# A gated delta rule on raw keys, with the small blocks of its inverse inverted on VectorE

## The chip, the cores and the metric

The kernel runs on the 8 cores of one Trainium2 chip. Every core computes the output for 128 of the 1024 tokens and runs the same program on inputs laid out for it. The time of an execution is that of the slowest core, in microseconds (us).

## The reference

One layer of a decoder: a mixer of three parallel branches and an MLP. The change lies in one branch, the gated DeltaNet (4 heads of 128, chunks of 64 tokens). Its core, shortened:

```python
qh = l2_norm(heads(q)) * GDN_DK ** -0.5          # q, k, v after conv and silu
kh = l2_norm(heads(k))
g = jnp.cumsum(g_per_token, axis=-1)             # within a chunk
decay = jnp.where(incl, jnp.exp(jnp.where(incl, diff, 0.0)), 0.0)
k_beta = k * beta[..., None]
a_strict = jnp.where(strict, einsum('bhnid,bhnjd->bhnij', k_beta, k) * decay, 0.0)
t_inv = triangular_solve(a_strict + eye, eye, lower=True)
u = t_inv @ (v * beta)
w = t_inv @ (k_beta * exp(g))
attn = einsum('bhnid,bhnjd->bhnij', q, k) * decay
k_dec = k * exp(g_last - g)
def step(state, xs):
    v_new = u_c - w_c @ state
    o = (q_c * exp(g_c)) @ state + attn_c @ v_new
    state = state * exp(gl_c) + k_dec_c.T @ v_new
    return state, o
o = rms_norm(o, norm_g) * silu(z)
```

## The kernel before, in words

The program has four stages, with a barrier of the compute engines between them: projection, delta rule, attention, late (output projection and MLP). Each engine has one hand-written order of instructions for each stage (`sp_delta`, `pool_delta`, `act_delta`, `dve_delta`, `pe_delta` for the delta stage) and waits on semaphores; `Steps` counts the named steps of a pair on one semaphore (GP of TensorE, GA of ScalarE, GV of VectorE).

The delta stage takes the 8 tiles of 128 tokens in 4 pairs, the tiles A and B of a pair side by side (`ab`). All 4 heads of a tile lie in one instruction on VectorE and ScalarE, and in four products on TensorE. For a pair TensorE turns k and v of both tiles to tokens on partitions (step `tok`). VectorE scales k in four ways (kn, kb, kbg, kd) and v (vb). TensorE turns kn and kb back (`tr`), broadcasts the sums of g by a product with ones and forms the grams of keys (`gram`). VectorE and ScalarE make the decayed matrix from them (DT, then AC, the two 64x64 diagonal blocks, and AT). The inverse is built by doubling: ZC starts from blocks of 2 (L898, on VectorE), and for each level of LV = 1 to 6 TensorE does a product `y`, a product `z` and a turn `t`, with copies by ScalarE (X, Y) and masks and subtractions by VectorE (U, ZC) between. Then u and w (`uw`), and the scan over the two tiles: `ws` (w times the state S), vnew, `st` (kd times vnew), S. The last tile (OWN) is the core's own; its q is turned, scaled and used as well.

Between these steps TensorE does filler: 672 slices (`pe_slice`, one 128x128 by 512 product each, L665) of the projection for the other branches, 36 of them in the stage before and 636 spread over the steps by the weights FILL. 48 slices make a piece of weights. SP loads a piece (`load_pieces`, when the buffer two pieces back is split), GpSimd splits it in a high and a low part (`split_pieces`, when the piece two back is used), ScalarE moves each finished half to staging (`act_halves`), and SP stores staging to DRAM. SP is one queue in program order (the part left out loads skT and svraw, 2 MB each):

```python
for piece in range(NST + 2):
    if piece < NST:
        load_pieces(sp, P_STAGED + piece, P_STAGED + piece + 1)
    if piece == NST - 2:
        GP.wait(sp, PAIRS - 1, "tokB")
        ...
    if piece >= 2:
        sp.wait_ge(half_evac, 2 * q + 2)      # q = piece - 2
        sp.dma_start(staged[q], staging[q % 2][:])
```

skT and svraw take the place of cT, the transposed k and v, in SBUF.

Of the kernel before, what the change touches and what calls it, by code (L numbers as in the profile page):

```python
# [17 lines left out]
P = 128  # L18
# [3 lines left out]
TB = T // P  # L22
# [39 lines left out]
G_SECTIONS = (("tri", P), ("dneg", P), ("ones", P), ("eye", HALF)) + tuple((f"l{i}", HALF) for i in range(6))  # L62
# [4 lines left out]
def gdn_constants():  # L67

    i = np.arange(P)
    row, col = i[:, None], i[None, :]  # L70
    f = lambda m: m.astype(np.float32)
    gdn = [f(row <= col), np.where(row <= col, 0.0, NEG).astype(np.float32), np.ones((P, P), np.float32)]
    row, col = row % HALF, col[:, 0:HALF]
    gdn.append(f(row == col))
    for level in range(6):
# [57 lines left out]
def build(nc, A, out):  # L133
    ctx = ExitStack()
    with ctx:
# [184 lines left out]
        beta, graw, gcs, dgl, eg, ekd, skb, skbg, skd, egl, sp_a, sp_b, sp_c = (  # L320
            s4(280 + 32 * i) for i in range(13))
        rk_all = scal(760, 36)
# [191 lines left out]
        def act_gates(act):  # L514
# [11 lines left out]
            nc.scalar.activation(rk_all, PS[:, 5, 0:36], ACT.Sqrt, bias=eps_t).then_inc(gs_a, 1)  # L526
# [19 lines left out]
        def dve_proj(dve):  # L546
# [24 lines left out]
            dstep(nc.vector.reciprocal(rk_all, rk_all))  # L571
            dstep(nc.vector.tensor_scalar(rq, rq, float(GD) ** -0.5, None, ALU.mult))
            dstep(nc.vector.tensor_tensor(skb, rk, beta, ALU.mult))
            dstep(nc.vector.tensor_tensor(skbg, skb, eg, ALU.mult))
            dstep(nc.vector.tensor_tensor(skd, rk, ekd, ALU.mult))
# [26 lines left out]
        tile_slots = {}  # L602
        SLOTS = ("kn", "kb", "kbg", "kd", "vb", "knT", "kbT", "DT", "trig", "AT", "Z")
        for i, n in enumerate(SLOTS):
            tile_slots[n] = [at(f"{n}{ab}", 134.25 + 22 * ab + 2 * i, [GH, P]) for ab in range(2)]
        kn, kb, kbg, kd, vb, knT, kbT, DT, trigs, AT, Z = (tile_slots[n] for n in SLOTS)
        trig, uu, wT = trigs, DT, kbT

        def compact(n, first):
            return [at(f"{n}{ab}", 134.25 + 22 * ab + 2 * SLOTS.index(first[0]) + first[1], [GH, HALF]) for ab in range(2)]  # L610
        Y, ZC, U, AC, X = (compact(n, first) for n, first in (("Y", ("kn", 0)), ("ZC", ("kn", 1)), ("U", ("kb", 0)),
                                                              ("AC", ("kb", 1)), ("X", ("knT", 0))))
        S, vnew = at("S", 178.25, [GH, P]), at("vnew", 180.25, [GH, P])
        qT, attnT = at("qT", 182.25, [GH, P]), at("attnT", 184.25, [GH, P])
        qn, qS = AT[1], AT[1]
# [3 lines left out]

        PAIRS = TB // 2  # L620
        LV = range(1, 7)
# [6 lines left out]
        SCAN = [n + ab for ab in "AB" for n in ("ws", "st")]  # L628
        PE_STEPS = both("tok", "tr", "gram", "xz", *levels, "uw") + SCAN
        GP = Steps(sem("gdn_pe"), PE_STEPS)  # L630
        GA = Steps(sem("gdn_act"), both("trs", "exp", "x0") +
                   [n for l in LV for n in both(f"y{l}", f"x{l}")][:-2] + both("w"))
        GV = Steps(sem("gdn_dve"), [n + ab for ab in "AB" for n in ("scaled", "trig")] +
                   [n + ab for ab in "AB" for n in ("dm", "dg")] +
                   [n + ab for ab in "AB" for n in ("at", "u0", "z0", "u1")] +
                   [n for l in LV for n in both(f"u{l + 1}", f"z{l}") if n[0] == "z" or l + 1 < LV[-1]] + both("u") +
                   [n + ab for ab in "AB" for n in ("v", "sd", "s")])
        qS_read, own_attn, oi_done, qe_done = (sem(n) for n in ("qS_read", "own_attn", "oi_done", "qe_done"))
# [9 lines left out]
        slices_after = [FIRST_SLICES + round(sum(weights[:i + 1]) * (SLICES - FIRST_SLICES) / sum(weights))  # L648
                        for i in range(len(weights))]

        def slices_before(step):
            return slices_after[step - 1] if step else FIRST_SLICES
# [28 lines left out]
        sb_in, neg_in = sem("sb_in"), sem("neg_in")  # L681

        def sp_delta(sp):
            sp.dma_start(sneg[:], A["c_sb"]).then_inc(neg_in, 16)
            for piece in range(NST + 2):
                if piece < NST:
                    load_pieces(sp, P_STAGED + piece, P_STAGED + piece + 1)
                if piece == NST - 2:
# [4 lines left out]
                    for dst, s in ((skT, S_SK), (svraw, S_SV)):  # L693
                        sp.dma_start(dst[:], staged[s:s + 4].rearrange("m p t -> p m t")).then_inc(sb_in, 16)
                if piece >= 2:
                    q = piece - 2
                    sp.wait_ge(half_evac, 2 * q + 2)
                    sp.dma_start(staged[q], staging[q % 2][:]).then_inc(stored[q % 2], 16)
# [6 lines left out]
        def pe_delta(pe):  # L705
            for q in range(PAIRS):
                def step(name, ins):
                    GP.done(ins)
                    i = q * len(PE_STEPS) + PE_STEPS.index(name)
# [1171 lines left out]
```

## Time and profile before

| | |
|---|---|
| time, median of 2 runs | 862.94 us (858.46 and 867.42) |
| the profiled execution | 847.17 us, span of its slowest core 845.3 us |
| spans of the 8 cores | 833.0 to 845.3 us |
| busy, slowest core | TensorE 765.4 us (91%), VectorE 463.2 (55%), ScalarE 312.4 (37%), GpSimd 94.0 (11%) |
| chain that ended last | TensorE 81%, VectorE 10%, DMA 4%, ScalarE 2% |

Times of rows are us from the start of the span. PE is TensorE, DVE VectorE, ACT ScalarE, POOL GpSimd, SPq the queue of SyncE. L665 is line 665 of the kernel. "[2.25 <-DVE ZC L898]" is the idle time before an instruction and what ended it. PEclk is the granted clock of TensorE as a share of full speed. Modelled durations of neighbouring matmuls overlap.

### The profile page before, as it was taken

The numbers are of one execution on the slowest core, as the hardware profiler recorded it, in microseconds if no ns is written. First come the engines' busy times: TensorE is split into PE (matmuls) and PEld (weight loads), VectorE is DVE, ScalarE is ACT, GpSimd is POOL, SyncE is SP. The second block draws the span as 40 slices with busy tenths as digits, with TensorE's granted clock in tenths as the row PEclk, the third lists the DMA queues.
The fourth block names the chain that finished last, engine by engine and source line by source line (L and its number), as shares of the span: only waits on it lengthen the run. The fifth ranks groups of instructions, "written<-read, shape, count | busy, mean of one in ns | idle before, by whom it ended". The sixth has DMA issues, their size and how long they took to land.

```text
span 845.3 us, 11772 instructions; the slowest of 8 cores (833.0 to 845.3 us)
## 1 busy us (share of the span) xinstructions
PE 765.4 (91%) x5002; PEld 576.1 (68%) x5002; DVE 463.2 (55%) x624; ACT 312.4 (37%) x430; POOL 94.0 (11%) x56
## 2 busy tenths in 40 slices
PE   2969999998999799989998996969989998689996
PEld 1737888876678567866885683636656676568885
DVE  2322346477235523453264336688577429779885
ACT  4322143243221222123122222445642346657772
POOL 0031223323011110201111000001030000000000
PEclk9969999999799989989997998989989999879999
DMA  8481111002011100111170008552213239959991
GB/s 280 159 285 29 48 51 53 26 26 94 7 51 51 50 23 29 51 50 52 50 249 26 13 39 273 206 199 76 75 50 115 85 101 298 341 196 328 330 362 58
DMA packets 21044, 103.24 MB, mean 122 GB/s; under 512 B 2640, under 2 KB 3072, under 8 KB 14848
## 3 DMA queue, kind: packets, MB, share of 16 engines
q1 hardware_dynamic: 20992, 102.49, 36.2%
q8 instruction: 40, 0.66, 0.3%
q14 instruction: 12, 0.10, 0.0%
HBM read 94.61 MB, written 7.86 MB: 121 GB/s over the span
## 4 chain that ended last, share of the span: by engine, by line
PE 81%; DVE 10%; DMA 4%; ACT 2%; issue 2%; SPq 0%; PEldq 0%; DVEq 0%; PEld 0%
PE PS L665 18%; PE PS L1596 12%; PE PS L244 12%; PE PS L1044 6%; PE PS L718 6%; PE PS L730 3%; PE PS L1318 3%; PE PS L1340 3%; PE PS L723 2%; PE PS L738 2%; PE PS L452 2%; PE PS L1374 2%; DMA own_raw<-in_w_own 1%; PE PS L1326 1%; DVE ZC L898 1%
## 5 line engine op out<-in xcount | busy, mean ns | idle before, releaser
L1582 DVE TENSOR_TENSOR late_lo<-ring,late_hi 128x2048 fp32r<-128x2048 f32 x41 | 93.4, 2289 | 11.2 <-ACT late_hi L1578 11.1
L665 PE MATMUL PS<-hT_hi,w_hi 128*128 128x512 f32 x224 | 97.5, 435 | 0.0
L665 PE MATMUL PS<-hT_lo,w_hi 128*128 128x512 f32 x224 | 96.7, 432 | 0.0
L665 PE MATMUL PS<-hT_hi,w_lo 128*128 128x512 f32 x224 | 96.4, 430 | 0.0
L1578 ACT ACTIVATE late_hi<-ring 128x2048 fp32r<-128x2048 f32 x41 | 78.4, 1916 | 20.0 <-PE PS L1596 12.9
L229 POOL CAST w_hi<-w_raw 128x1024 fp32r<-128x1024 f32 x23 | 24.3, 1055 | 368.0 <-PE PS L665 229.0
L231 POOL TENSOR_TENSOR w_lo<-w_raw,w_hi 128x1024 fp32r<-128x1024 f32 x23 | 58.2, 2533 | 1.8
L1044 PE MATMUL PS<-gate_raw,h_own 128*128 128x512 f32 x96 | 50.4, 653 | 4.6 <-DMA gate_raw<-in_w_own 3.8
L665 PEld LDWEIGHTS PS<-hT_hi,w_hi 128*128 128x128 f32 x224 | 43.4, 194 | 8.4
L665 PEld LDWEIGHTS PS<-hT_hi,w_lo 128*128 128x128 f32 x224 | 43.6, 195 | 8.0
L665 PEld LDWEIGHTS PS<-hT_lo,w_hi 128*128 128x128 f32 x224 | 43.7, 195 | 7.5
L676 ACT ACTIVATE staging<-PS 128x512 f32<-128x512 f32 x28 | 16.7, 596 | 80.9 <-PE PS L665 80.8
L827 ACT ACTIVATE X<-PS 128x256 f32<-128x256 f32 (+1 forms) x48 | 18.3, 383 | 76.4 <-PE PS L745 64.8
L244 PE MATMUL PS<-hT_hi,w_hi 128*128 128x512 f32 x144 | 45.4, 396 | 0.0
L244 PE MATMUL PS<-hT_lo,w_hi 128*128 128x512 f32 x144 | 44.5, 390 | 0.0
L244 PE MATMUL PS<-hT_hi,w_lo 128*128 128x512 f32 x144 | 44.4, 389 | 0.0
L907 DVE TENSOR_TENSOR U<-AC,consts 128x256 f32<-128x256 f32 x32 | 17.2, 544 | 38.7 <-PE PS L738 38.7
L1044 PEld LDWEIGHTS PS<-gate_raw,h_own 128*128 128x128 f32 x96 | 17.4, 200 | 26.3 <-issue 19.8
L541 DVE SCALAR_TENSOR_TENSOR acc<-xpad,small,acc 128x1024 f32<-128x1024 f32 x16 | 34.7, 2169 | 0.6
L539 DVE TENSOR_SCALAR acc<-xpad,small 128x1024 f32<-128x1024 f32 x8 | 6.0, 754 | 51.7 <-ACT xpad L498 51.7
L730 PEld LDWEIGHTS PS<-ZC,Y 64*64 64x64 f32 x640 | 24.9, 151 | 13.2 <-issue 9.1
L498 ACT ACTIVATE xpad<-PS 128x1024 f32<-128x1024 f32 x8 | 8.2, 1026 | 64.2 <-PE PS L244 64.2
(325 smaller groups left out, 1521.8 us busy)
## 6 DMA issues: line engine op xcount, KB each, us to landing
ring<-in_w_own SPq DMA_DIRECT2D x42, 1024.0 KB, 10.2
gate_raw<-in_w_own SPq DMA_DIRECT2D x24, 512.0 KB, 6.3
w_raw<-in_w_ctx SPq DMA_DIRECT2D x23, 512.0 KB, 4.2
own_raw<-in_w_own SPq DMA_DIRECT2D x4, 2048.0 KB, 12.7
staged<-staging SPq DMA_DIRECT2D x14, 512.0 KB, 2.9
xin<-in_x SPq DMA_DIRECT2D x8, 512.0 KB, 5.4
skT<-staged SPq DMA_DIRECT2D x1, 2048.0 KB, 10.6
svraw<-staged SPq DMA_DIRECT2D x1, 2048.0 KB, 16.0
```

Of the source, the lines that this page charges most:

```text
L231: nc.gpsimd.tensor_tensor(w_lo[b][:], w_raw[b][:], w_hi[b][:].bitcast(F32), ALU.subtract).then_inc(w_split, 1)
L244: last = nc.tensor.matmul(PS[:, 2 * b + h, :], w[b][:, k, :], r[:, k, h * 512:(h + 1) * 512], start=(k == 0 and first), stop=(k == KT - 1 ...
L541: dstep(nc.vector.scalar_tensor_tensor(out=a, in0=x[:, base + i:base + i + n], scalar=w(i), in1=a, op0=ALU.mult, op1=ALU.add))
L665: last = nc.tensor.matmul(PS[:, 6 + half, :], w[b][:, k, :], r[:, k, s], start=(n == 0), stop=(n == PER_JOB - 1))
L718: last = nc.tensor.matmul(dst[:, h], lhs[:, h], rhs[:, h], start=True, stop=True)
L730: last = nc.tensor.matmul(dst[r, h, TOP], lhs[r, h], rhs[r, h], start=True, stop=True)
L1044: last = nc.tensor.matmul(PS[:, 6, :], h_own[:, kt, 4:OWNH], gate_raw[i % GRAW][:, k], start=(kt == 0), stop=(kt == KT - 1))
L1318: last = nc.tensor.matmul(pair(0)[:, a:a + w], QT[r, m], keys[r, first * P + a:first * P + a + w], start=True, stop=True)
L1340: last = nc.tensor.matmul(unit_out, pT[u % 2][:, j], vals[:, first + j, ND * g:ND * g + ND], start=(j == 0), stop=(j == n - 1))
L1578: nc.scalar.activation(late_hi[i % NSPLIT][:], ring[i % NRAW][:], ACT.Copy).then_inc(late_high, 1)
L1582: nc.vector.tensor_tensor(late_lo[i % NSPLIT][:], ring[i % NRAW][:], late_hi[i % NSPLIT][:].bitcast(F32), ALU.subtract).then_inc(late_low, 1)
L1596: ins = nc.tensor.matmul(PS[:, bank, :], x[:, k0 + j], half[i % NSPLIT][:, j], start=(first and j == 0 and a), stop=(last and j == SLABS - ...
```

## The change

The keys are no longer normalised first. The grams are formed from cT, the raw transposed keys, and the row norms and beta are put into the matrix as one factor of its rows (kp = beta over the squared norm). v is scaled by the norm (kn). w is not formed: the scan takes the raw keys times the state, scales it by exp(g), subtracts it from the scaled v and applies the inverse once (`cs`, `tu`, `st`). The own tile's output is scaled by q's norm at the end.

The grams and the decayed matrices of all 8 tiles are made ahead of the first pair (points pre0 to pre7, VectorE's `prepare`) and kept (AC, AO). Of each 64x64 block the four 16x16 diagonal blocks are packed into D16 by a mask and a reduction. SP stores them to DRAM and loads them so that each of 128 partitions has one block, 4 tiles at a time; VectorE inverts them there by 15 rank-one steps (`solve`), SP stores the result and loads it back into D16. Levels 1 to 3 then fall away (LV = 4 to 6). The second group of 4 tiles is solved after the scan of the first pair. Filler weights are new. SP's order is written out; staging is stored three pieces behind instead of two, svraw is loaded at piece 13, and skT after all staging, in two halves.

```diff
-        LV = range(1, 7)
+        LV = range(4, 7)
...
-        FILL = {"tokB": 8, "trB": 3, "gramA": 2, "gramB": 8, "xzB": 1} | {n: 4 for n in SCAN}
-        weights = [FILL.get(n, 0.5) for n in PE_STEPS] * PAIRS
+        FILL = {"tokB": 14, "xzB": 6, "y4B": 6, "z4B": 6, "t4B": 6, "y5B": 6, "z5B": 6, "t5B": 6, "y6B": 6, "z6B": 3} | {
+            n: 8 for n in SCAN}
+        weights = [9] * (TB - 1) + [40] + [FILL.get(n, 0.5) for n in PE_STEPS] * PAIRS
...
+            def blocks_in(g):
+                for t in range(GT * g, GT * g + GT):
+                    PV.wait(sp, t // 2, "r" + "AB"[t % 2])
+                    sp.dma_start(blk_in[t], D16[:, t]).then_inc(blk_stored, 16)
+                sp.wait_ge(blk_stored, 16 * GT * (g + 1))
+                if g:
+                    sp.wait_ge(solved, g)
+                for h in range(GH):
+                    sp.dma_start(blA[32 * h:32 * h + 32],
+                                 blk_in[GT * g:GT * g + GT, :, h].rearrange("t (b j) i -> (t b) j i", j=SOLVED)).then_inc(
+                        blk_loaded, 16)
+
+            def blocks_out(g):
+                sp.wait_ge(solved, g + 1)
+                sp.dma_start(blk_out[g], R[:]).then_inc(out_stored, 16)
+                sp.wait_ge(out_stored, 16 * (g + 1))
+                src = blk_out[g].rearrange("(h2 c t p b) j i -> c p (b j) t h2 i", h2=2, c=2, t=GT, p=2)
+                for c in range(2):
+                    for p in range(2):
+                        for h2 in range(2):
+                            sp.dma_start(D16[HB[c], GT * g:GT * g + GT, 2 * h2 + p], src[c, p][:, :, h2]).then_inc(
+                                out_loaded, 16)
+            piece_in(0)
+            piece_in(1)
+            piece_in(2)
+            blocks_in(0)
+            piece_out(0)
+            piece_in(3)
+            blocks_out(0)
+            piece_out(1)
+            piece_in(4)
+            blocks_in(1)
+            piece_out(2)
+            piece_in(5)
+            blocks_out(1)
+            for piece in range(6, NST + 3):
...
+                piece_out(piece - 3)
+            GP.wait(sp, PAIRS - 1, "csB")
+            for m in (0, 2):
+                sp.dma_start(skT[:, m:m + 2], staged[S_SK + m:S_SK + m + 2].rearrange("m p t -> p m t")).then_inc(
+                    sk_in[m // 2], 16)
...
+            for t in range(TB):
...
+                if t >= 2:
+                    PV.wait(pe, t // 2 - 1, "a" + x)
+                turn(bank(ab, 0), gcs[:, t].unsqueeze(2).to_broadcast([P, GH, P]))
+                if t == OWN:
+                    heads(bank(ab, 2), cT[:, 0:GH, s], cq)
+                heads(bank(ab, 1), cT[:, 0:GH, s], cT[:, 0:GH, s]).then_inc(pre_gram, 1)
+                fill(f"pre{t}")
...
+                    step("cs" + x, heads(bank(ab, 1), cT[:, 0:GH, s], S))
+                    GV.wait(pe, q, "u" + x)
+                    step("tu" + x, heads(bank(ab, 0), Z[ab], vb[ab]))
+                    if t < OWN:
+                        GA.wait(pe, q, "v" + x)
+                        step("st" + x, heads(bank(ab, 2), kd[ab], vnew))
...
+                    PV.done(tt(U[ab][:], AC[t][:], mask("d16"), ALU.mult))
+                    PV.wait(dve, q, "m" + x)
+                    PV.done(nc.vector.tensor_reduce(D16[:, t], U[ab][:].rearrange("p h (m i) -> p h i m", i=SOLVED), AX_X, ALU.add))
+
+            def solve(g):
+                if g:
+                    dve.wait_ge(out_stored, 16 * g)
...
+                dve.wait_ge(blk_loaded, 16 * GH * (g + 1))
+                for j in range(SOLVED - 1):
+                    n, w = j + 1, SOLVED - 1 - j
+                    prod = outer[:, 0:n, 0:w]
+                    dstep(tt(prod, blA[:, j:j + 1, j + 1:SOLVED].to_broadcast([P, n, w]),
+                             R[:, 0:n, j:j + 1].to_broadcast([P, n, w]), ALU.mult))
+                    ins = tt(R[:, 0:n, j + 1:SOLVED], R[:, 0:n, j + 1:SOLVED], prod, ALU.subtract)
...
+            for q in range(PAIRS - 1):
+                prepare(q)
+            solve(0)
+            prepare(PAIRS - 1)
+            for q in range(PAIRS):
+                levels_of(q)
+                scan(q)
+                if q == 0:
+                    solve(1)
...
+            pe.wait_ge(sk_in[m // 2], 16)
```

## Rows read from the trace of the kernel before

**Rows 1.** Delta stage: length, busy PE, PEld, DVE, ACT, POOL, then PEclk, DMA, GB/s

```profile
186.16:505.00 318.84, 304.80 (x2652) 233.91 (x2652) 139.28 (x279) 73.45 (x159) 41.62 (x24) 0.94 0.16 54
```

**Rows 2.** Groups by line, TensorE: busy, mean ns, idle before and its releaser

```profile
L745 PE MATMUL PS<-ident,ZC 128*128 128x128 f32 x80 | 16.8, 295 | 13.6 <-DVE ZC L898 13.6
```

**Rows 3.** Timeline of TensorE in one level, first pair (start us, us)

```profile
227.14 0.46 PE L738 MATMUL PS<-X,U 64*64 64x64 f32 x16
...
232.23 0.46 PE L738 MATMUL PS<-X,U 64*64 64x64 f32 x16
```

**Rows 4.** Timeline of TensorE around turns and grams, third pair

```profile
352.95 0.60 PE L723 MATMUL PS<-ident,kn 128*128 128x128 f32 x4
353.38 0.60 PE L723 MATMUL PS<-ident,kb 128*128 128x128 f32 x4
...
356.77 1.02 PE L765 MATMUL PS<-trig,consts 128*128 128x512 f32 x2
357.63 1.05 PE L718 MATMUL PS<-kbT,knT 128*128 128x128 f32 x8
358.44 0.48 PE L665 MATMUL PS<-hT_hi,w_hi 128*128 128x512 f32 x1
```

**Rows 5.** The chain of work that ended last: eleven filler slices

```profile
252.98 2.51 PE PS L665 x11
```

**Rows 6.** Timeline of TensorE, third pair: the wait for a ZC

```profile
369.54 0.44 PE L745 MATMUL PS<-ident,ZC 128*128 128x128 f32 x2 [2.25 <-DVE ZC L898]
```

**Rows 7.** The same columns, the stretch after that wait

```profile
372.00:376.00 4.00, 4.00 (x47) 2.67 (x49) 0.85 (x2) 0.38 (x1) 0.00 (x0) 0.50 0.02 4
```

**Rows 8.** Groups by line and shape: VectorE in the first two pairs

```profile
L892 DVE TENSOR_TENSOR AC<-PS,DT 64x256 f32<-64x256 f32 x8 | 3.3, 418 | 0.1
...
L885 DVE TENSOR_TENSOR DT<-DT,small 128x512 f32<-128x512 f32 x4 | 2.8, 692 | 0.1
...
L902 DVE TENSOR_TENSOR U<-AC,consts 128x256 f32<-128x256 f32 x4 | 1.7, 426 | 0.1
```

**Rows 9.** Groups by line and shape: a strided reduction, attention stage

```profile
L1269 DVE TENSOR_REDUCE P<-sc 128x126 f32<-128x504 f32 x1 | 1.0, 1024 | 0.0
```

**Rows 10.** Timeline of VectorE: small dependent steps ahead of the delta stage

```profile
185.64 0.19 DVE L574 TENSOR_TENSOR small<-small 128x32 f32<-128x32 f32 x1
185.86 0.19 DVE L575 TENSOR_TENSOR small<-small 128x32 f32<-128x32 f32 x1
```

**Rows 11.** Timeline of all engines, first pair: GpSimd's split and VectorE

```profile
208.35 2.60 POOL L231 TENSOR_TENSOR w_lo<-w_raw,w_hi 128x1024 fp32r<-128x1024 f32 x1
208.79 3.21 DVE L898 TENSOR_TENSOR ZC<-consts,U 64x128 f32<-64x128 f32 x4
```

**Rows 12.** DMA issues: count, KB each, median us from issue to landing

```profile
w_raw<-in_w_ctx SPq DMA_DIRECT2D x23, 512.0 KB, 4.2
...
staged<-staging SPq DMA_DIRECT2D x14, 512.0 KB, 2.9
...
skT<-staged SPq DMA_DIRECT2D x1, 2048.0 KB, 10.6
...
small<-in_gdn_a_log SPq DMA_DIRECT2D x1, 2.0 KB, 19.0
small<-in_gdn_dt_bias SPq DMA_DIRECT2D x1, 2.0 KB, 18.7
```

**Rows 13.** Timeline of SP's queue: two loads of a few bytes

```profile
42.20 0.53 SPq L365 DMA_DIRECT2D small<-in_gdn_a_log  x1
42.77 0.51 SPq L366 DMA_DIRECT2D small<-in_gdn_dt_bias  x1
```

**Rows 14.** DMA queues: packets, MB, share of 16 engines' span

```profile
q1 hardware_dynamic: 20992, 102.49, 36.2%
```

**Rows 15.** The chain of work that ended last, end of the delta stage

```profile
504.42 2.67 DMA staged<-staging
...
507.98 7.11 DMA gate_raw<-in_w_own
```

More of the change, by code:

```diff
@@ L73, in gdn_constants @@
     row, col = row % HALF, col[:, 0:HALF]
-    gdn.append(f(row == col))
-    for level in range(6):
+    gdn += [f(row == col), f(row // 16 == col // 16)]
+    for level in (4, 5):
         b = 1 << level
@@ L681, in build, with piece_in, piece_out @@
         sb_in, neg_in = sem("sb_in"), sem("neg_in")
+        sk_in = [sem(f"sk_in{m}") for m in range(2)]
         def sp_delta(sp):
             sp.dma_start(sneg[:], A["c_sb"]).then_inc(neg_in, 16)
-            for piece in range(NST + 2):
+            def piece_in(piece):
+                load_pieces(sp, P_STAGED + piece, P_STAGED + piece + 1)
+            def piece_out(q):
+                sp.wait_ge(half_evac, 2 * q + 2)
+                sp.dma_start(staged[q], staging[q % 2][:]).then_inc(stored[q % 2], 16)
+            def blocks_in(g):
[33 more added lines that the diff above has]
+            for piece in range(6, NST + 3):
                 if piece < NST:
-                    load_pieces(sp, P_STAGED + piece, P_STAGED + piece + 1)
-                if piece == NST - 2:
+                    piece_in(piece)
+                if piece == NST - 1:
                     GP.wait(sp, PAIRS - 1, "tokB")
@@ L692, in sp_delta @@
                         sp.wait_ge(stored[i], 16 * (S_KC // 2))
[L693 to L698, printed above, removed]
+                    sp.dma_start(svraw[:], staged[S_SV:S_SV + 4].rearrange("m p t -> p m t")).then_inc(sb_in, 16)
+                piece_out(piece - 3)
[3 more added lines that the diff above has]
+                    sk_in[m // 2], 16)
             for i in range(2):
@@ L705, in pe_delta, with bank, heads, turn @@
         def pe_delta(pe):
+            def bank(ab, k):
+                return bank4(3 * ab + k)
+            def heads(dst, lhs, rhs):
+                for h in range(GH):
+                    last = nc.tensor.matmul(dst[:, h], lhs[:, h], rhs[:, h], start=True, stop=True)
+                return last
+            def turn(dst, src, eye=ident[:]):
+                for h in range(GH):
+                    last = nc.tensor.transpose(dst[:, h], src[:, h], eye)
+                return last
+            def fill(point):
+                for n in range(slices_before(point), slices_after[POINTS.index(point)]):
+                    pe_slice(pe, n)
+            for t in range(TB):
+                ab, x = t % 2, "AB"[t % 2]
+                s = slice(t * P, (t + 1) * P)
+                if t >= 2:
[5 more added lines that the diff above has]
+                fill(f"pre{t}")
             for q in range(PAIRS):
@@ L708, in step @@
                     GP.done(ins)
[L709 to L724 removed]
+                    fill(f"{q}{name}")
                 def blocks(dst, lhs, rhs):
@@ L748, in pe_delta @@
                     GV.wait(pe, q - 1, "sB")
+                else:
+                    PV.wait(pe, PAIRS - 1, "aB")
                 for ab, x in enumerate("AB"):
@@ new lines, in levels_of @@
+                    tt(kd[ab][:], bank4(3 * ab), overd(kpd[:, t]), ALU.mult)
+                    GV.done(tt(vb[ab][:], bank4(3 * ab + 1), overd(kn[:, t]), ALU.mult))
+                for ab, x in enumerate("AB"):
+                    t = 2 * q + ab
+                    dve.wait_ge(out_loaded, 128 * (t // GT + 1))
+                    if q == 0:
+                        PV.wait(dve, PAIRS - 1, "r" + x)
+                    wide = [P, GH, HALF // SOLVED, SOLVED]
+                    GV.done(tt(ZC[ab][:].rearrange("p h (m i) -> p h m i", i=SOLVED),
+                               D16[:, t].unsqueeze(2).to_broadcast(wide),
+                               mask("d16").rearrange("p h (m i) -> p h m i", i=SOLVED), ALU.mult))
+                    GV.done(tt(U[ab][:], AC[t][:], mask("l4"), ALU.mult))
@@ L906, in dve_delta @@
                             GP.wait(dve, q, f"y{l}{x}")
[L907 removed]
+                            GV.done(tt(U[ab][:], AC[2 * q + ab][:], mask(f"l{l + 1}"), ALU.mult))
                     for ab, x in enumerate("AB"):
```

257 lines of the change are left out of this document (113 added, 144 removed).

## Prediction

> **What bounds the kernel now.** The first view is the table by stage, read for the stage that the change rewrites: from 186.2 to 505 us all engines are in the delta stage, TensorE is busy for 304.8 of 318.8 us and VectorE for 139, at a mean granted clock of 0.94 [rows 1]. So TensorE sets this stage, and time is to be had only by taking TensorE work or TensorE waiting out of it. The second view is the groups by line: the one wait of TensorE there that counts is for the first inverse blocks ZC (L898), 13.6 us over four pairs of tiles [rows 2]. The third is the timeline of TensorE in one level of the inverse and around the transposes [rows 3, 4]: there the cost of a step is the distance from its start to the start of the next, less the filler slices between at 2.51 / 11 = 0.228 us each [rows 5]. Modelled durations overlap, so I do not add those up. The clock is read beside it: a wait of 2.25 us ended at 369.5, and from 372 to 376 us the granted clock was 0.50 [rows 6, 7], 1.2 of 2.4 GHz. Over the stage the clock cost 6% of 318.8 = 19.1 us, or 4.8 us a pair [rows 1].
>
> **What goes from TensorE.** Levels 1 to 3 of the inverse go. One level for both tiles takes 232.23 - 227.14 = 5.09 us with 8 slices in it [rows 3], so 5.09 - 1.82 = 3.27 us; three of them 9.8 us a pair. The turns of kn and kb go: four groups of four turns at 353.38 - 352.95 = 0.43 us [rows 4], 1.7 us a pair. The broadcast product for the decay (0.86 us) becomes four turns of gcs (0.43): 0.9 us a pair. Of u and w, two groups of four products, one is left: 357.63 to 358.44 is 0.81 us a group [rows 4], 1.6 us a pair. That is 14.0 us a pair, 56.2 us in four; the turns of q (two of 0.43) and the last state product (0.81) make it 57.9. The gram products, the token turns, levels 4 to 6, the two state products of a tile and all 636 slices stay, some of them elsewhere. The ZC wait goes with the work that caused it, and so does the clock that it cost: 13.6 + 19.1, less some 1.7 us that I count in both, 31 us. Together 88.9 us leave the stage, if no new wait took their place.
>
> **What comes: the lead-in.** The grams and masks of all eight tiles now stand ahead of the first pair. TensorE has 8 x (0.43 + 0.81) + 0.81 + 103 slices = 34.2 us of work there. VectorE has for one pair two 128x512 steps per tile (0.69 each), then per tile one more, three quarter steps of 0.42, a mask of 0.43 [rows 8] and a strided reduction. The reduction isn't shown at this size: between 0.43 (a step of as many elements) and half of the 1.02 us of a strided one over 504 elements [rows 8, 9]; I take 0.5, since the stride is of its kind. That is 8.6 us a pair. Started at 186.4, held back by the second gram until 190.9, three pairs end near 215.4.
>
> **The solve.** It has 30 dependent steps on 1 to 64 elements, 1360 in all. Steps of 32 elements follow each other at 0.22 us [rows 10]; 32 and 256 elements differ by 0.235 us [rows 8, 10], 1.05 ns an element. So 30 x 0.235 = 7.1, with two clears 7.8 us. The two-sided broadcast isn't in the trace: at worst the 2.0 ns an element of the strided step [rows 9], 1.4 us more, and below 0.22 us a step no row goes. All operands lie in SBUF, and such a step was held until GpSimd's subtraction ended: 3.21 us for four steps of 0.29, the subtraction 2.60 [rows 11]. I count one hold in the solve (2.6) and 1 us before it: the solve ends at 226.8. The last pair's masks follow it on VectorE (8.4 us up to the last one), and TensorE's first token turn waits for them, until 235.2. The lead-in so takes 48.8 us, 14.6 of them waiting. ScalarE's evacuation of the fourth half stands behind an exponential that waits for VectorE; that only stops TensorE earlier in the same wait.
>
> **The blocks' way through DRAM.** SP waits for the reductions, stores the blocks, waits, and issues four loads; after a solve one store, a wait, and eight loads. A way has 2048 pieces of 64 bytes, 128 for each of 16 engines. The nearest row is two loads of 128 pieces of 16 bytes: issued at 42.20 and 42.77, landed after 19.0 and 18.7 us [rows 12, 13], 0.27 us apart, 34 ns a piece on each engine, 4.4 us a way. From below, the bytes at the rate of a weight load (512 KB in 4.2 us [rows 12]) give 1.1 us. From above, the mean packet, 36.2% of 16 x 845.3 us over 20992 packets [rows 14], is 233 ns: 29.9 us a way. I take 34 ns, the one row of small pieces. The first way then lands at 216 to 218, about when VectorE comes to the solve; the way back lands near 237, before the first ZC step would start anyway: 235.2, one tile's turns, four scalings of 0.69 and a mask, 4.1 us, 239.3. Cover gone, each costs its excess.
> For this the Trainium skill has a rule against the change: in DMA: Bandwidth & Descriptors, Measured, a small transfer has a floor of about 10.5 ns a packet over all engines. By it, as an estimate, a way would take 21.5 us. The trace does not agree: the two small loads would land 1.3 us apart by it, not 0.27.
>
> **What SP holds up.** SP is one queue in order. After the weight load of piece 5 it waits for the second solve, which VectorE starts only when the scan of pair 0 is done. Behind that wait stand the load of piece 6 and the stores of staging that ScalarE needs. TensorE needs piece 6 at slice 288, the last filler of the token turns of pair 1, some 6.5 us after the last state update of pair 0 (1.1 us of filler, then 1.76 us of turns and 16 slices). SP gets to it after the solve (7.8), the store (2.9 [rows 12]), eight issues of 0.57 ([rows 13], 4.6), then the load lands after 4.2 and GpSimd splits it in 1.04 + 2.60 [rows 11, 12]: 23.5 us. TensorE waits 17.0 us. VectorE's own delay by the solve (7.8, then 3 us of scaling) lies inside this.
> Both waits are longer than the 2.25 us behind which the clock fell [rows 6], so each costs another 4.8 us: 9.6.
>
> **The rest.** In a pair the steps are covered: 7 slices (1.6 us) and the other tile's product against a product's 0.46 us [rows 3] and a copy; in the scan 9 slices and the product, 2.9 us, against two VectorE steps (1.4) and the product's end. If the cover is gone by a hold of 2.6 us, the rest of it shows; I take 3 us for all pairs. One more small step ends the projection: 0.2 us. At the end skT is loaded only when SP has stored the last staging. Before, SP stored it at 504.42, and the first gate weights landed 7.11 us after 507.98 [rows 15]. Now 2 MB go between; alone they took 10.6 us [rows 12]. From 504.8 they end near 515, 7 us after the gate's issue, so the gate comes between 0 and 7 us later; I take 4.4, as the transfers share the engines. The extra scaling of the output lies inside that.
>
> **Sum.** 88.9 - (14.6 + 17.0 + 9.6 + 3 + 4.4 + 0.2) = 40 us less. The profiled execution took 847.2 us (span 845.3); so 807. The two timed runs lie at 858.5 and 867.4, median 862.9, 16 us above the profiled one; the same 40 us give 823 on their scale.
>
> **Rivals.**
> 1. TensorE keeps waiting inside the pairs: the first ZC step is done 4.1 us after the start of the token turns, TensorE wants it after 5.4. A hold of 2.6 us [rows 11] in that stretch makes a wait of 1.3 us or, for both tiles, 2, and the clock may fall with it (4.8). In three pairs 20 us: 20 us gained, 827, or 843 on the runs' scale. For it: in the first pair of before GpSimd's split fell on the ZC steps [rows 11]. Against: it is now tied to other slices.
> 2. The pieces cost as a whole packet, 233 ns: the slower end. The way in, the way out and the weight load behind the second way out lie on the path one after the other, at 25.5 us more each. The first costs 22.9 (the hold falls away), the second 22.7 and a clock drop of 4.8, the third 25.5: 76 us more, 36 slower than before, 883 (899). By the same terms the gain is under 17 us from 96 ns a piece and the kernel over 17 us slower from 187 ns. For it: all packets of the trace are that dear on the mean. Against: those carry 4.9 KB, and the two small loads were far cheaper.
> 3. The pieces are dear, but less so, between these two points. At 140 ns a way takes 13.6 us more: 11.0 in the first, 10.7 and a clock drop of 4.8 in the second, 13.6 in the third, 40 us, and the whole gain is gone: 847 (863). For and against as above. By the page's figure, as an estimate 168 ns on each engine, it would be 858.
> 4. The change gains more: no hold, a shorter lead-in, the clock not falling in it. Waits of 30 instead of 49 us: 59 gained, 788 (804).
>
> **Chances.** Forecast, 28 to 58 us gained (805 to 835): 0.60. Rival 1, 17 to 28 us: 0.15. Dear pieces up to 187 ns, within 17 us: 0.12; above that (rival 2): 0.06. Rival 4: 0.07. Seventeen us are 2%, about what a measurement of this kernel can tell from no change. So faster 0.82, same 0.12, slower 0.06. The range of 803 to 850 takes in the forecast, rival 1 and the edge of the dear pieces; a solve 1.4 us longer, twice, lies in it.
>
> **What the profile after would show.** Right: the stage near 274 us instead of 319; a TensorE wait of about 15 us before the first token turn and one of about 17 us in the token filler of the second pair, released by GpSimd's split; no ZC wait in the last two pairs, which take some 48 us each; steps of the solve at 0.24 us. Wrong: block loads that land later than 10 us after their issue; waits before the first block products of every pair; a solve over 15 us; skT landing after 518.

## The result, and the profile after

The changed kernel takes 813.0 us, the median of 11 runs (811.9 to 814.0), the kernel before beside it 858.8 us (10 runs): ratio 0.949, 95% interval 0.945 to 0.953. The forecast was 823 us in a range of 803 to 850. In every one of those 11 runs, as in part of the runs of either kernel on other chips, some cores had a lower mean granted clock (0.91 to 0.92; in the profile it is the last stage, at 0.81), so the ratios leave out the slowest executions of either kernel, and the experiments are compared by runs in which no core's mean was under 0.935: 849.1 us before (15 runs, 846.4 to 853.1) and 801.8 us after (3 runs). The gain by these is 47 us; the sum of the prediction was 40.

The profiled execution took 812.0 us, span 810.2 us, on core 3. First the table by stage (columns as in [rows 1]): the whole delta stage, then the lead-in up to the first token turn, then the four pairs.

```profile
185.46:450.40 264.94, 234.28 (x1708) 188.74 (x1708) 110.76 (x251) 45.23 (x94) 41.94 (x24) 0.94 0.19 60
185.46:237.80 52.34, 40.62 (x209) 33.68 (x210) 46.22 (x100) 8.95 (x14) 7.70 (x4) 0.87 0.15 41
237.80:286.82 49.02, 47.50 (x375) 37.93 (x373) 17.68 (x35) 8.55 (x19) 6.88 (x4) 1.00 0.13 38
286.82:355.04 68.22, 50.80 (x376) 40.02 (x375) 19.58 (x58) 8.93 (x20) 13.69 (x8) 0.85 0.27 88
355.04:402.29 47.25, 47.25 (x375) 38.17 (x373) 13.97 (x30) 9.06 (x20) 9.86 (x6) 1.00 0.13 47
402.29:449.35 47.06, 47.06 (x374) 38.09 (x373) 13.30 (x29) 9.14 (x20) 3.82 (x3) 1.00 0.22 79
```

The stage fell from 318.84 us [rows 1] to 264.94, that is by 53.9 us. The third and fourth pair have a TensorE that is busy throughout at full clock. What is lost stands in two rows: the lead-in (11.7 us idle and a clock of 0.87) and the second pair (17.4 us idle, 0.85). The table of TensorE's waits names them (total us, times, longest), for 180 to 470 us:

```profile
PE PS L676 <- POOL w_lo L231: 17.4, 1, 17.4
PE PS L1443 <- DMA skT<-staged: 7.8, 1, 7.8
PE PS L676 <- ACT staging L687: 6.5, 1, 6.5
PE PS L773 <- DVE AO L938: 5.2, 3, 2.2
PE PS L814 <- DVE ZC L976: 1.5, 1, 1.5
...
PE PS L773 <- DVEq L190: 1.2, 1, 1.2
```

Of the 13.6 us of waiting for ZC [rows 2] 1.5 are left, all in the first pair. In the lead-in TensorE waits 5.2 us, in three waits, for masks of VectorE and 6.5 us, up to 230.5, for ScalarE's evacuation; 1.2 us stand ahead of its first turn. Behind the 6.5 us it has 19 slices left, and its first token turn starts at 237.7 without a wait.

The solve in the lead-in, in the timeline of VectorE (start, us):

```profile
217.85 0.17 DVE L956 TENSOR_TENSOR outer<-blA,R 128x15 f32<-128x15 f32 x1
218.06 0.17 DVE L958 TENSOR_TENSOR R<-R,outer 128x15 f32<-128x15 f32 x1
...
218.94 0.98 DVE L958 TENSOR_TENSOR R<-R,outer 128x39 f32<-128x39 f32 x1
219.96 0.21 DVE L956 TENSOR_TENSOR outer<-blA,R 128x48 f32<-128x48 f32 x1
220.21 2.29 DVE L958 TENSOR_TENSOR R<-R,outer 128x48 f32<-128x48 f32 x1
...
224.32 0.23 DVE L958 TENSOR_TENSOR R<-R,outer 128x64 f32<-128x64 f32 x1
```

and GpSimd in the same stretch:

```profile
218.84 1.04 POOL L229 CAST w_hi<-w_raw 128x1024 fp32r<-128x1024 f32 x1 [23.31 <-DMA w_raw<-in_w_ctx]
219.96 2.47 POOL L231 TENSOR_TENSOR w_lo<-w_raw,w_hi 128x1024 fp32r<-128x1024 f32 x1
```

Steps follow each other at 0.21 to 0.26 us; two of them are held, and end when the cast (219.88) and the subtraction (222.43) end, as in [rows 11].

The second pair, in SP's queue: first start, us from there to the end of the last issue, count.

```profile
244.93 0.43 SPq L214 DMA_DIRECT2D w_raw<-in_w_ctx  x1
293.46 0.32 SPq L721 DMA_DIRECT2D blk_out<-R  x1
295.19 5.13 SPq L727 DMA_DIRECT2D D<-blk_out  x8
300.37 0.59 SPq L214 DMA_DIRECT2D w_raw<-in_w_ctx  x1
```

SP stands from 245.4 to 293.5 us in the wait for the second solve, then issues nine small DMAs, and only then the load of piece 6. GpSimd and TensorE follow it, GpSimd first:

```profile
306.29 1.04 POOL L229 CAST w_hi<-w_raw 128x1024 fp32r<-128x1024 f32 x1 [44.97 <-DMA w_raw<-in_w_ctx]
307.41 2.34 POOL L231 TENSOR_TENSOR w_lo<-w_raw,w_hi 128x1024 fp32r<-128x1024 f32 x1
```

```profile
309.80 0.79 PE L676 MATMUL PS<-hT_hi,w_hi 128*128 128x512 f32 x1 [17.42 <-POOL w_lo L231]
```

The pieces of the blocks are cheap. The DMA issues (KB each, median us to landing), and the row of the queue that answers to [rows 14]:

```profile
q1 hardware_dynamic: 31024, 103.44, 39.2%
...
blk_in<-D SPq DMA_DIRECT2D x8, 32.0 KB, 3.1
blA<-blk_in SPq DMA_DIRECT2D x8, 32.0 KB, 3.2
blk_out<-R SPq DMA_DIRECT2D x2, 128.0 KB, 1.7
D<-blk_out SPq DMA_DIRECT2D x16, 16.0 KB, 2.4
```

There are 10,032 packets more, and the queue's time rose from 36.2% of 16 x 845.3 us to 39.2% of 16 x 810.2, by 186 us: 18.5 ns a packet on one engine, good to about 1 ns as the shares are rounded.

### The profile page after: what moved, and what is told of

Same layout as the page of the kernel before. It is cut to its first block, busy times and chain, and to the rows that moved or that the text cites. A ratio compares the mean times of both kernels' runs of the same rounds, so it can differ in the third digit from the quotient of the medians.

```text
span 810.2 us, 9798 instructions; the slowest of 8 cores (788.3 to 810.2 us)
## 1 busy us (share of the span) xinstructions
PE 708.4 (87%) x4058; PEld 542.2 (67%) x4058; DVE 436.8 (54%) x599; ACT 283.8 (35%) x365; POOL 94.3 (12%) x56
## 3 DMA queue, kind: packets, MB, share of 16 engines
q1 hardware_dynamic: 31024, 103.44, 39.2%
## 4 chain that ended last, share of the span: by engine, by line
PE 76%; DVE 12%; DMA 5%; issue 2%; ACT 2%; SPq 1%; POOL 0%; PEldq 0%; DVEq 0%; PEld 0%; POOLq 0%
PE PS L676 17%; PE PS L1684 14%; PE PS L244 12%; PE PS L1132 6%; PE PS L768 4%; PE PS L1406 3%; PE PS L1428 3%; PE PS L452 2%; PE PS L1463 2%; DMA own_raw<-in_w_own 2%; PE PS L1414 1%; DVE late_lo L1670 1%; DVE R L958 1%; PE PS L799 1%; PE PS L773 1%
## 5 line engine op out<-in xcount | busy, mean ns | idle before, releaser
L676 PE MATMUL PS<-hT_hi,w_hi 128*128 128x512 f32 x224 | 94.1, 420 | 24.0 <-POOL w_lo L231 17.4
L676 PE MATMUL PS<-hT_hi,w_lo 128*128 128x512 f32 x224 | 92.6, 413 | 0.0
L676 PE MATMUL PS<-hT_lo,w_hi 128*128 128x512 f32 x224 | 92.0, 411 | 0.0
L676 PEld LDWEIGHTS PS<-hT_hi,w_hi 128*128 128x128 f32 x224 | 43.5, 194 | 32.8 <-POOL w_lo L231 17.8
L676 PEld LDWEIGHTS PS<-hT_lo,w_hi 128*128 128x128 f32 x224 | 43.6, 195 | 8.6
L676 PEld LDWEIGHTS PS<-hT_hi,w_lo 128*128 128x128 f32 x224 | 43.3, 193 | 8.9
L244 PE MATMUL PS<-hT_hi,w_hi 128*128 128x512 f32 x144 | 45.4, 396 | 0.0
L244 PE MATMUL PS<-hT_lo,w_hi 128*128 128x512 f32 x144 | 44.5, 390 | 0.0
L244 PE MATMUL PS<-hT_hi,w_lo 128*128 128x512 f32 x144 | 44.4, 389 | 0.0
L244 PEld LDWEIGHTS PS<-hT_lo,w_hi 128*128 128x128 f32 x144 | 27.0, 188 | 5.8
L244 PEld LDWEIGHTS PS<-hT_hi,w_lo 128*128 128x128 f32 x144 | 27.0, 188 | 5.7
L244 PEld LDWEIGHTS PS<-hT_hi,w_hi 128*128 128x128 f32 x144 | 26.6, 188 | 5.6 <-issue 0.5
```

What stands on the lines that cost most here:

```text
L244: last = nc.tensor.matmul(PS[:, 2 * b + h, :], w[b][:, k, :], r[:, k, h * 512:(h + 1) * 512], start=(k == 0 and first), stop=(k == KT - 1 ...
L676: last = nc.tensor.matmul(PS[:, 6 + half, :], w[b][:, k, :], r[:, k, s], start=(n == 0), stop=(n == PER_JOB - 1))
```

## The experiments

Each is an edit of the changed kernel. The column in the middle is the median over all runs; beside it stands the ratio to the kernel before on the same chip, with its interval. The last one holds only the runs chosen above for comparison, with their count.

| kernel | all runs; ratio | us, runs |
|---|---|---|
| the changed kernel again | 802.3; 0.938 (0.926 to 0.950) | 801.8, 3 |
| SP's order | 789.6; 0.932 (0.923 to 0.940) | 789.5, 3 |
| skT early | 796.8; 0.939 (0.931 to 0.947) | 796.3, 3 |
| levels 4 and 5 repeated | 841.3; 0.989 (0.985 to 0.993) | 841.2, 7 |
| turns and vb product repeated | 815.3; 0.957 (0.952 to 0.961) | 815.1, 5 |
| no rank-one steps | 785.4; 0.924 (0.914 to 0.933) | 785.0, 3 |
| fuller lead-in | 800.3; 0.933 (0.919 to 0.947) | 795.3, 3 |
| second solve split | 789.5; 0.917 (0.906 to 0.928) | 783.3, 3 |
| four edits together | 775.7; 0.905 (0.884 to 0.925) | 774.6, 4 |
| fuller lead-in, SP mended | 791.9; no interval | 780.1, 1 |
| four edits, piece 4 earlier | 779.5; no interval | 774.7, 1 |

**The yardstick.** The changed kernel, nothing edited.

> The changed kernel itself, unaltered, on the chip on which the others run, as their yardstick. In its first profile six of eight cores had a granted clock of 0.81 from 700 us on, and the two others, at 1.00, ended at 788 and 798 us. Theory (that low clock in the last stage belongs to the chip and the moment): 798 to 802 us here, so that skT early is worth 2 to 5 us, the other order of SP 9 to 12, the repeated products 39 to 43. Rival (the change brings the low clock): 810 to 814 here too, and the gains of those kernels are about 15 us larger.

Measured: 799.9, 801.8 and 802.3 us. In its profile the stretch of the last stage that has a clock of 0.81 in the first one stands at 0.99 (first the first profile, core 3, then this one, core 2; columns as above):

```profile
700.00:780.00 80.00, 80.00 (x317) 66.76 (x316) 63.05 (x38) 52.28 (x37) 0.00 (x0) 0.81 0.99 320
```

```profile
700.00:780.00 80.00, 79.37 (x362) 65.32 (x361) 70.28 (x43) 59.22 (x42) 0.00 (x0) 0.99 0.96 322
```

In the first profile itself the low clock isn't on every core: cores 6 and 7 have 1.00 and 0.99 in the same stretch (core 6):

```profile
700.00:780.00 80.00, 80.00 (x370) 66.21 (x369) 68.81 (x42) 56.68 (x43) 0.00 (x0) 1.00 0.85 286
```

So the changed kernel runs without the low clock too; why every run on the first chip had it on some cores is open. All differences below are from 801.8 us, which was taken on one of the three chips used. The kernel before takes 847.8, 848.6 and 850.0 us on the three, so a difference is good to some 2 us.

**What left TensorE: products of the inverse put back.** The turn ahead of level 4, the Y products and the ZC products are each done four times over (here the one for Y):

```diff
+                            for _ in range(REPEAT):      # REPEAT = 3
+                                cross_blocks(ab, U[ab], X[ab])
                             step(f"y{l}{x}", cross_blocks(ab, U[ab], X[ab]))
```

> The turns, the Y products and the ZC products of level 4 are done four times over in every pair, which puts the TensorE work of three levels back and nothing else: no copies, no masks, no waits. By the prediction's price (3.27 us a level and pair of tiles, 9.8 us a pair) 39 us more: 852 us, 36 to 42 more. Rival A (a level's distance held waiting for ScalarE and VectorE too, the products alone are cheaper): under 28 us more, below 841. Rival B (each repeated group costs more than in the trace of before, since the clock falls with it): over 45 more, above 858.

Measured: 841.2, which is 39.4 us more; the expectation had reckoned from 813. It is the number expected, but by luck, since the edit puts back more than three levels. Its lines for Y and ZC serve level 4 and level 5 alike, so for three levels' worth of turns it adds six levels' worth of Y and of ZC products. The records of the ZC product show it (kernel before, changed kernel, this one):

```profile
L730 PE MATMUL PS<-ZC,Y 64*64 64x64 f32 x640 | 30.8, 243 | 0.0
```

```profile
L799 PE MATMUL PS<-ZC,Y 64*64 64x64 f32 x256 | 10.0, 223 | 0.0
```

```profile
L800 PE MATMUL PS<-ZC,Y 64*64 64x64 f32 x1024 | 32.8, 219 | 1.3 <-issue 1.3
```

The change took 384 records off; 768 were put back. (The turns are 80, 32 and 80.) What one group costs is read in the third pair, where four Y products of a tile now stand together (changed kernel, then this one, with the slice behind them):

```profile
362.69 0.46 PE L807 MATMUL PS<-X,U 64*64 64x64 f32 x16
363.08 0.50 PE L676 MATMUL PS<-hT_hi,w_hi 128*128 128x512 f32 x1
```

```profile
385.78 1.16 PE L808 MATMUL PS<-X,U 64*64 64x64 f32 x64
386.87 0.51 PE L677 MATMUL PS<-hT_hi,w_hi 128*128 128x512 f32 x1
```

Three more take 1.09 - 0.39 = 0.70 us, 0.23 each. Read in the same way a ZC product costs 0.47 and a turn 0.22. With these prices the edit comes to 39 us, as measured, but three levels alone to 1.84 us a level (0.92 for each tile) and 22 us in all, not 39. Rival A's number is thus the right one for the products alone, though not its reason: the only waits of TensorE for these steps in the kernel before are those for the first ZC [rows 2]. The other 1.43 us of a level's 3.27 lie at the changes between slices and small products. The 8 slices of the level in [rows 3] take 2.81 us, each from its start to the next one, instead of 1.82 in a row (the first of them takes 0.43), and a product behind a slice takes longer than one behind its like (0.39 instead of 0.23 for Y):

```profile
227.53 0.49 PE L665 MATMUL PS<-hT_lo,w_hi 128*128 128x512 f32 x1
227.96 0.46 PE L738 MATMUL PS<-X,U 64*64 64x64 f32 x16
```

Whether the change got all of this back no run shows by itself; the profiles answer for the sum, further down. Rival B doesn't hold: the mean granted clock is 0.94 as in the yardstick.

**What left TensorE: turns and products.**

```diff
-                    turn(bank(ab, 0), cT[:, 0:GH, s])
-                    step("tok" + x, turn(bank(ab, 1), cT[:, GH:2 * GH, s]))
+                    for _ in range(2):
+                        turn(bank(ab, 0), cT[:, 0:GH, s])
+                        last = turn(bank(ab, 1), cT[:, GH:2 * GH, s])
+                    step("tok" + x, last)
...
+                    heads(bank(ab, 0), Z[ab], vb[ab])
                     step("tu" + x, heads(bank(ab, 0), Z[ab], vb[ab]))
```

> Every pair does its token turns twice (four groups of four turns more, 0.43 us each by the prediction) and the product with vb twice for each tile (two groups more, 0.81 us each): the turns of kn and kb and the second of the u and w products, put back as TensorE work alone. The pairs of the changed kernel are 1.5 to 2 us shorter than the sum of the prediction made them. Theory (the groups were priced right, the surplus is clock and waiting of the kernel before): 4 x (1.7 + 1.6) = 13.4 us more than the 801.8 of the changed kernel, 814 to 817 us. Rival (the turns and products cost more than the distance from start to start gave, and the surplus lies here): 19 us or more, 820 or above. A gain hidden by the steps around them, under 10 us, below 811, would say that the groups were priced too dear.

Measured: 815.1, 13.3 us more (13.4 expected). Here the counts are as meant: 128 records of the token turns instead of 64, and as many of the vb product. So putting back shows 22 + 13.3 us of the 57.9 us of work that the prediction took off TensorE.

**The wait in the second pair: SP's order.**

```diff
             piece_in(5)
+            piece_in(6)
+            piece_out(3)
             blocks_out(1)
-            for piece in range(6, NST + 3):
+            for piece in range(7, NST + 3):
```

> The load of weight piece 6 and the store of staging 3 stand ahead of SP's wait for the second solve. Theory (SP's queue held the piece back): the 17.4 us wait of TensorE in the token filler of the second pair goes; what is late next is the second solve on VectorE (it ended 293.4 us in the changed kernel), four scalings of 0.69 and two masks behind it, against a TensorE that would come at 292.4: a wait for ZC of 4 to 5 us. Gain 13 us, and up to 18 if the clock no longer falls: 795 to 800 us. Rival (the solve itself or its way back holds TensorE, the piece only came late beside it): the same wait stands before the ZC step, gain under 6 us, 807 or more.

Measured: 789.5, 12.3 us less. The wait of 17.4 us is gone from TensorE's table, and the one that was late next stands in the timeline:

```profile
297.30 0.44 PE L816 MATMUL PS<-ident,ZC 128*128 128x128 f32 x2 [3.61 <-DVE ZC L978]
```

The wait hung on the queue's order: with the load ahead of it, 3.6 us of the solve remain (4 to 5 expected).

**The second solve split.** On top of SP's order, `solve` is a generator, and VectorE takes a few of its steps between its steps of the second pair:

```diff
-                if q == 0:
-                    solve(1)
+                if q == 1:
+                    second.append(solve(1))
...
                             GV.done(tt(U[ab][:], AC[2 * q + ab][:], mask(f"l{l + 1}"), ALU.mult))
+                            some(q, 2)
...
+                if piece == 9:
+                    blocks_out(1)
```

> With SP's new order, the second solve stands in small groups of steps between VectorE's steps of the second pair instead of ahead of it; its blocks go out later. Theory (only the third pair needs them, VectorE has gaps in a pair): the ZC wait of 3.6 us that was left goes, 785 to 787 us. Rival (each group of steps, 1 to 2.5 us, delays a step that TensorE waits for): as much comes back in waits, 789 us or more.

Measured: 783.3, 6.2 us less than with SP's order alone, more than the wait of 3.6. Of the other 2.6 us some 1.7 are the clock: after the 3.6 us wait the kernel with SP's order alone had 0.58 from 298 to 300 us and 0.93 from 300 to 312, here both are 1.00 (the second stretch, first SP's order, then the split solve):

```profile
300.00:312.00 12.00, 12.00 (x131) 8.50 (x130) 1.69 (x4) 2.69 (x7) 3.42 (x2) 0.93 0.57 185
```

```profile
300.00:312.00 12.00, 12.00 (x138) 8.82 (x132) 6.22 (x25) 1.96 (x6) 0.00 (x0) 1.00 0.09 35
```

VectorE's gaps in a pair take the 30 steps without any new wait of TensorE's.

**The solve's part in both waits.** This kernel leaves out the fifteen rank-one steps of both solves.

```diff
-                for j in range(SOLVED - 1):
-                    ...
+                nc.vector.memset(flat[:, 0:SOLVED * SOLVED:SOLVED + 1], 1.0).then_inc(solved, 1)
```

> Leaves out the fifteen rank-one steps of both solves, so the inverse blocks stay identities; loads, stores and waits remain. Theory (the solve lies on the path twice): the wait before the first token turn is shorter by the 30 steps and the holds in them, 7 to 10 us, and the wait behind SP's queue in the second pair by 7: 14 to 17 us less, 796 to 799 us. Rival A (the blocks' ways through DRAM or the preparing of the last pair set the end of the lead-in): under 3 us less there and 7 in the second pair, 803 to 806. Rival B (both waits are SP's and the transfers' alone): under 4 us, 809 or more.

Measured: 785.0, 16.8 us less. The one wait of TensorE for GpSimd's split:

```profile
PE PS L676 <- POOL w_lo L231: 9.4, 1, 9.4
```

The wait of 6.5 us for ScalarE is gone, and that for the split is 8 us shorter: the solve lies on the path twice. The ways through DRAM, which this kernel keeps, don't set the end of the lead-in. The 9.4 us that are left of the second wait are SP's: its wait, the store, the eight loads, and the load and split of piece 6.

**The attention's start: skT early.**

```diff
             for piece in range(6, NST + 3):
...
+                if piece == NST + 2:
+                    GP.wait(sp, PAIRS - 1, "csB")
+                    ...                                  # the two loads of skT
                 piece_out(piece - 3)
-            GP.wait(sp, PAIRS - 1, "csB")
-            ...
```

> The two loads of skT stand ahead of the last staging store in SP's queue instead of behind it. Theory (the attention starts late because skT lands late): TensorE's wait of 7.8 us for skT at the start of the attention goes, gain 5 to 8 us, 805 to 808 us. Rival (the transfers share the engines, so the gate weights come later by as much): gain under 2 us, 811 to 814.

Measured: 796.3, 5.5 us less. The wait for skT went; the gate weights, which the changed kernel didn't wait for, come late in its place (TensorE's waits):

```profile
PE PS L1133 <- DMA gate_raw<-in_w_own: 5.8, 2, 4.3
```

In the kernel before, that wait was 3.8 us: the rival's mechanism is there, at 2 us instead of all. The first compress product starts 24.2 us after the last product of the delta stage, as in the kernel before, where the yardstick has 31.9; 1.5 us of the waits for the gate come behind it.

**A fuller lead-in.** On top of SP's order, 40 slices go from the pairs to the lead-in, and ScalarE takes the halves that are ready ahead of the last exponentials.

```diff
-        weights = [9] * (TB - 1) + [40] + ...
+        weights = [9] * (TB - 1) + [80] + ...
...
+            EARLY_HALVES = [1, 1, 2, 2, 2, 3, 5, 5]
...
-                    catch_up(f"pre{2 * q + ab}")
+                    act_halves(act, early[0], EARLY_HALVES[2 * q + ab] * PER_JOB)
```

> With SP's new order, 40 slices more stand in the lead-in (taken from the fillers of the pairs, 8% of each), and ScalarE evacuates the halves ahead of the last two exponentials. Theory (TensorE stands idle in the lead-in while VectorE works, and the pairs have cover to spare): the wait of 6.6 us goes, 40 slices of 0.228 move into idle time, 9 us less than with SP's order alone: 779 to 783 us. Rival (the fillers were the cover of the steps in the pairs): waits for ZC, Y and Z come up in every pair, 787 us or more.

Measured: 795.3, a miss: 6 us slower than SP's order alone, not 9 faster. By the number the rival won, but not by its mechanism. TensorE's waits (235 to 450 us), then ScalarE at that point:

```profile
PE PS L809 <- ACT X L884: 8.0, 1, 8.0
PE PS L816 <- DVE ZC L981: 6.2, 2, 4.3
PE PS L676 <- POOL w_lo L231: 4.1, 1, 4.1
```

```profile
311.43 0.60 ACT L687 ACTIVATE staging<-PS 128x512 f32<-128x512 f32 x1 [23.93 <-DMA staged<-staging]
311.92 0.66 ACT L884 ACTIVATE X<-PS 128x256 f32<-128x256 f32 x2
```

The copy of X stands on ScalarE behind an evacuation, that one behind a staging store, and the store in SP's queue behind the second solve: the slices had run ahead of the pieces that SP's order provides for. The wait of 4.1 us is the same for piece 4 behind the first solve. So the two points of the queue were moved, with the second solve left whole:

```diff
             piece_in(3)
+            piece_in(4)
             blocks_out(0)
             piece_out(1)
-            piece_in(4)
...
+                if piece == 9:
+                    blocks_out(1)
```

> The fuller lead-in again, with the second solve whole as in the changed kernel, and with two more steps of SP's queue moved: the load of piece 4 stands ahead of the wait for the first solve, the second blocks_out behind the store of staging 6. Theory (the fuller lead-in lost its gain to SP's queue: 4.1 us for the split of piece 4, 8.0 us for ScalarE's copy of X behind a staging buffer that SP had not stored): both waits go, what is left is the ZC wait of about 4 us behind the second solve: 779 to 784 us. Rival (the fillers taken from the pairs were cover): other waits of the pairs take their place, 788 us or more.

Measured: 780.1, from one run, 9.4 us less than SP's order alone. Both waits are gone; the ZC waits (6.2 us) are left, and 1.6 us at the first token turn. So the fillers taken from the pairs were not the cover of their steps.

**All together.** SP's order, the split solve, the fuller lead-in and skT early, whose diffs stand above.

> SP's order, the split solve, the fuller lead-in and skT early together. Theory: the gains add, since they lie in different stretches: 789.5 less 3.6, 9 and 3 is 774 us, 770 to 778. Rival (fewer fillers in the second pair leave the split solve without cover): 780 to 786 us.

Measured: 774.6, 27 us less than the changed kernel and 74 us less than the kernel before. No version here is faster by more than the runs can tell.

> All four edits together, and the load of piece 4 ahead of the wait for the first solve. Theory: the wait of 3.1 us that TensorE had in the first pair for the split of piece 4 goes, and the lower clock behind it (0.83 from 240 to 250 us, 1.7 us): 775 less 4 to 5, 769 to 772 us. Rival (piece 4 is split no earlier, since GpSimd waits for TensorE to be done with piece 2): 774 to 776 us.

Measured: 774.7, from one run, against 772.4 to 777.5: no difference that these runs can tell, and a miss for the theory. Its mechanism did work: the wait of 3.1 us for piece 4 is gone, but TensorE now waits for the last mask of the lead-in, once more than in the kernel with all edits (5.2 us in three waits there):

```profile
PE PS L777 <- DVE AO L945: 6.8, 4, 2.2
```

## Why the prediction was right, and where its sizes were off

- **What leaves TensorE: right in sum, its working shown in part.** The stage's row of before has 14.0 us without TensorE work, and in steps of 1 us its busy time loses 17.9 us to the granted clock (busy time times what the clock lacks to 1.00): 32 us, where the prediction has 31. The changed kernel loses 30.7 and 7.1. What is left is work at full clock: 286.9 us before, 227.2 after. The difference is 59.7 us, where 57.9 were predicted. Putting work back shows less of it: 13.3 us for turns and the vb product at their price, and 22 of the 39.2 us for three levels. The other 17 are the changes between slices and small products, which the distance from start to start holds; the two profiles bear them out in sum only, as the slices stand in longer rows now. The broadcast product, the turns of q and the last state product (5.3 us) were not tried.
- **The lead-in: right in size, not in form.** 14.6 us of waiting were predicted, 11.7 measured; the solve was to end at 226.8 and ended at 227.9, the last mask at 236.1 instead of 235.2. ScalarE's evacuation behind the exponential stops TensorE as named. But the wait predicted before the first token turn isn't there: 5.2 of the 11.7 us are waits for masks of earlier tiles, and the 19 slices behind the evacuation end 1.6 us after the last mask. The kernel without rank-one steps shows that the solve sets the wait for ScalarE.
- **The solve: right.** 7.7 us without a hold (285.8 to 293.4), against 7.8; the hold in the first one is 2.8 us over two steps, against 2.6. Here the Trainium skill (SBUF — State Buffer, Who interferes with whom) has a rule: VectorE and GpSimd share a pair of ports as a lock, held for a whole instruction. The rows agree: each held step ends within 0.1 us of a GpSimd instruction, and the step that starts together with the subtraction (219.96) isn't held.
- **The blocks' way: cheaper than taken.** 34 ns a piece on each engine were taken, 18.5 measured; the loads land after 2.4 to 3.2 us. TensorE doesn't wait for a landing of the blocks, so rivals 2 and 3 fall. On the path are only the store of the second way out and its eight issues, 6.9 us of SP's queue ahead of the load of piece 6 (7.5 predicted). The rule of the Trainium skill (DMA: Bandwidth & Descriptors, Measured) that the prediction weighed, 10.5 ns a packet over all engines, is stated there for loads issued from GpSimd; as an estimate it would be 168 ns on each engine. For these transfers from SP's queue the trace does not agree, by a factor of nine.
- **SP's queue: right.** 17.0 us predicted, 17.4 and 16.0 in the two profiles of the changed kernel. Moving it gave the wait back but for the solve behind it.
- **The clock behind the two waits: there, but taken too dear.** 9.6 us were predicted, 4.8 for each wait. By the granted clock, summed as above, 2.9 us are lost behind the 6.5 us wait and 2.5 behind the 17.4 us. Another 1.7 are lost behind the 2.2 us wait for a mask, which the prediction didn't have; together 7.1. The clock in these stretches is 0.50, that is 1.2 GHz (here behind the 6.5 us):

```profile
231.46:233.46 2.00, 2.00 (x6) 1.55 (x5) 1.91 (x5) 0.26 (x1) 0.00 (x0) 0.50 0.24 25
```

- **Cover in the pairs: not needed.** 3 us were set aside for holds; one wait of 1.5 us came. Rival 1 would have had 2 us in each of three pairs.
- **skT and the gate: somewhat more than taken.** 4.4 us predicted. The first compress product starts 30.3 us after the last product of the delta stage instead of 24.2, 6 us later; 5.5 came back by loading skT early.

In sum the stage became shorter by 53.9 us where the prediction's terms for it give 88.9 - 44.2 = 44.7. Of these 9 us, 6.4 are costs that came cheaper (37.8 instead of 44.2), 2.7 what left TensorE. Of the 10 us between 823 and 813, 4 are the scale (862.9 for the two runs of before that were shown, 858.8 in the runs beside the result), 6 the terms.

## What to carry over

A change that takes work off the engine that sets the end is worth the distance from start to start of its instructions, less the filler: 57.9 us by that price, 59.7 by the two profiles. The products alone cost less (22 of 39 us for the levels), as part of the distance is the change between them and the filler. So before a run that puts work back is read by its time, count in its trace what it put back: here the expected time came from twice the products. What the change costs lies in queues: a wait put into SP's queue holds back every load and store behind it, so list what stands there and when each is needed, and do it anew when work is moved, since the order that served 103 slices failed with 143. Dependent steps that only a later turn needs can go into the gaps of an engine, a few at a time.

## What the runs showed of the hardware

- The 10,032 small packets to and from DRAM cost about 18.5 ns each on one engine, less than a twelfth of the mean packet of the kernel before (233 ns, [rows 14]).
- A step of VectorE on 15 to 64 elements, with operands broadcast on both sides (L956) or on neither (L958), takes 0.17 to 0.23 us, and dependent ones follow at 0.21 to 0.26: the broadcast costs nothing that these rows show.
- GpSimd's cast holds VectorE as its subtraction does (0.98 us for a step of 0.2).
- Small products between slices cost more than in a row: a level's products take 1.84 us when repeated back to back. With 8 slices between them the level takes 3.27 us more than 8 slices in a row.
- Under a TensorE that is busy throughout, the granted clock was 0.81 for 80 us on six cores and 0.99 and 1.00 on two others, in one and the same execution. This is neither of the levels 0.5 and 1.0 that these traces show around a wait; what sets it is open.
